# Moving the overflow block of a mixture of experts from the middle of the expert loop to its start

## The diff under test

The overflow loop moves on TensorE, VectorE, ScalarE and GpSimd from behind pair 15 to behind pair 1. The constants in its waits follow. The pair loops, which it had split in two, become one. On SyncE all fetches of overflow weights stand ahead of the fetches of pairs 2 and up; before, the first one did, and the others stood in the middle.

```diff
--- before.py
+++ after.py
@@ -1571,7 +1571,6 @@
             HJ = NJ // 2
             HC = [slice(0, C), slice(C, P)]
             NIT = NPR // NS
-            MID = NIT // 2
             wg_raw = [qkvT[:, NT, :], qkvT[:, NT + 1, :], xg[0][:], xg[1][:]]
 
             def first(p, n):
@@ -1582,32 +1581,24 @@
 
             @blk.sync
             def _(sp):
-                def fetch_over(v):
-                    e = sp.value_load(eov[0:1, ds(v, 1)], min_val=0, max_val=NE - 1)
-                    wait_alone(sp, s_od, v + 1)
-                    sp.dma_start(wup_x[:], up_p[:, ds(e, 1), :, :]).then_inc(s_oup, 16)
-                    sp.dma_start(wdn_x[:], dn_p[:, ds(e, 1), :, :]).then_inc(s_odn, 16)
-
-                def fetch_pairs(first_, last_):
-                    with sp.Fori(first_, last_) as i:
-                        for k in range(NS):
-                            p = NS * i + k
-                            wait_alone(sp, s_u, p + 1)
-                            for c in G2:
-                                fetch_up(sp, k, c, ds(p + NS + NPR * c, 1))
-                            wait_alone(sp, s_d, p + 1)
-                            for c in G2:
-                                fetch_down(sp, k, c, ds(p + NS + NPR * c, 1))
-
                 n_over = sp.value_load(nov[0:1, 0:1], min_val=0, max_val=NOV)
                 sp.sem_inc(s_od, 1)
                 with sp.If(n_over > 0):
-                    fetch_over(0)
-                fetch_pairs(0, MID)
-                with sp.If(n_over > 1):
-                    with sp.Fori(1, n_over) as v:
-                        fetch_over(v)
-                fetch_pairs(MID, NIT - 1)
+                    with sp.Fori(0, n_over) as v:
+                        e = sp.value_load(eov[0:1, ds(v, 1)], min_val=0, max_val=NE - 1)
+                        wait_alone(sp, s_od, v + 1)
+                        sp.dma_start(wup_x[:], up_p[:, ds(e, 1), :, :]).then_inc(s_oup, 16)
+                        sp.dma_start(wdn_x[:], dn_p[:, ds(e, 1), :, :]).then_inc(s_odn, 16)
+
+                with sp.Fori(0, NIT - 1) as i:
+                    for k in range(NS):
+                        p = NS * i + k
+                        wait_alone(sp, s_u, p + 1)
+                        for c in G2:
+                            fetch_up(sp, k, c, ds(p + NS + NPR * c, 1))
+                        wait_alone(sp, s_d, p + 1)
+                        for c in G2:
+                            fetch_down(sp, k, c, ds(p + NS + NPR * c, 1))
 
                 for j in range(NWJ):
                     if j >= NRAW:
@@ -1661,9 +1652,8 @@
 
                 pool.wait_ge(s_clear, NS + 1)
                 over_tokens(0)
-                with pool.Fori(1, MID + 1) as i:
-                    for k in range(NS):
-                        turn(i, k)
+                for k in range(NS):
+                    turn(1, k)
                 n_over = pool.value_load(nov[0:1, 0:1], min_val=0, max_val=NOV)
                 with pool.If(n_over > 0):
                     with pool.Fori(0, n_over) as v:
@@ -1675,7 +1665,7 @@
                                                      bounds_check=2 * T - 1, oob_is_err=False).then_inc(s_osto, 16)
                         wait_alone(pool, s_osto, 16 * v + 16)
                         over_tokens(v + 1)
-                with pool.Fori(MID + 1, NIT) as i:
+                with pool.Fori(2, NIT) as i:
                     for k in range(NS):
                         turn(i, k)
                 for k in range(NS):
@@ -1714,9 +1704,6 @@
                 tokens(0, 0)
                 for k in range(NS):
                     pair(0, k)
-                with act.Fori(1, MID) as i:
-                    for k in range(NS):
-                        pair(i, k)
                 n_over = act.value_load(nov[0:1, 0:1], min_val=0, max_val=NOV)
                 with act.If(n_over > 0):
                     with act.Fori(0, n_over) as v:
@@ -1726,7 +1713,7 @@
                         nc.scalar.activation(sil_x[:], ps_u[0][HC[0], 0:FE], ACT.Silu).then_inc(s_osil, 1)
                         act.wait_ge(s_od, v + 2)
                         nc.scalar.activation(ye_x[:, HF[0]], ps_y[HC[0], 0, :], ACT.Copy).then_inc(s_oy0, 1)
-                with act.Fori(MID, NIT - 1) as i:
+                with act.Fori(1, NIT - 1) as i:
                     for k in range(NS):
                         pair(i, k)
                 i, p = NIT - 1, NPR - NS
@@ -1784,9 +1771,6 @@
                 tokens(0, 0)
                 for k in range(NS):
                     pair(0, k)
-                with dve.Fori(1, MID) as i:
-                    for k in range(NS):
-                        pair(i, k)
                 n_over = dve.value_load(nov[0:1, 0:1], min_val=0, max_val=NOV)
                 with dve.If(n_over > 0):
                     with dve.Fori(0, n_over) as v:
@@ -1798,7 +1782,7 @@
                         nc.vector.tensor_copy(hT_x[:], ps_h[:, :, 0:C]).then_inc(s_ohx, 1)
                         dve.wait_ge(s_od, v + 2)
                         nc.vector.tensor_copy(ye_x[:, HF[1]], ps_y[HC[0], 1, :]).then_inc(s_oy1, 1)
-                with dve.Fori(MID, NIT - 1) as i:
+                with dve.Fori(1, NIT - 1) as i:
                     for k in range(NS):
                         pair(i, k)
                 i, p = NIT - 1, NPR - NS
@@ -1869,8 +1853,8 @@
                     down(k, p, landed(i))
 
                 def over(v):
-                    pe.wait_ge(s_x0, NS * MID + 1)
-                    pe.wait_ge(s_x1, NS * MID + 1)
+                    pe.wait_ge(s_x0, NS + 1)
+                    pe.wait_ge(s_x1, NS + 1)
                     wait_alone(pe, s_ogat, 16 * v + 16)
                     for j in range(NJ):
                         last = nc.tensor.transpose(ps_x[j // HJ][:, j % HJ, 0:C], xg_x[:, j:D:NJ], ident[0:C, 0:C])
@@ -1887,8 +1871,8 @@
                     last.then_inc(s_ohT, 1)
                     pe.wait_ge(s_ohx, v + 1)
                     pe.wait_ge(s_odn, 16 * v + 16)
-                    pe.wait_ge(s_y0, NS * MID)
-                    pe.wait_ge(s_y1, NS * MID)
+                    pe.wait_ge(s_y0, NS)
+                    pe.wait_ge(s_y1, NS)
                     for h in range(2):
                         for f in range(NJF):
                             last = nc.tensor.matmul(ps_y[HC[0], h, :], hT_x[:, f, :], wdn_x[:, f, HF[h]], start=f == 0, stop=f == NJF - 1)
@@ -1899,14 +1883,11 @@
                 turn_tokens(0, 0, 16)
                 for k in range(NS):
                     pair(0, k)
-                with pe.Fori(1, MID) as i:
-                    for k in range(NS):
-                        pair(i, k)
                 n_over = pe.value_load(nov[0:1, 0:1], min_val=0, max_val=NOV)
                 with pe.If(n_over > 0):
                     with pe.Fori(0, n_over) as v:
                         over(v)
-                with pe.Fori(MID, NIT - 1) as i:
+                with pe.Fori(1, NIT - 1) as i:
                     for k in range(NS):
                         pair(i, k)
                 for k in range(NS):
```

## The computation

```python
def _hierarchical_moe(xn, w_group_router, w_expert_router, w_up, w_down):
    ...
    gate = g_w * (e_w / jnp.sum(e_w, axis=-1, keepdims=True))
    expert = g_idx * EXPERTS_PER_GROUP + e_idx
    ...
    def expert_block(args):
        x_blk, e = args
        a, b = jnp.split(x_blk @ w_up[e], 2, axis=-1)
        return (jax.nn.silu(a) * b) @ w_down[e]

    yb = lax.map(expert_block, (xb, block_expert)).reshape(P, D)
    y = jax.ops.segment_sum(yb * buf_w[:, None].astype(yb.dtype), buf_tok, num_segments=N)
    return y.reshape(B, T, D)
```

## Where the time went without the edit

| | us |
|---|---|
| median of 3 runs | 1534.96 |
| lowest and highest | 1533.87, 1537.17 |
| profiled execution | 1533.87 |
| its span in the trace | 1532.1 |
| TensorE busy in it | 1254.3 (82%) |
| VectorE busy in it | 683.0 (45%) |
| ScalarE busy in it | 318.3 (21%) |
| chain that ended last, DMA of the up weights | 19% of the span |
| chain that ended last, TensorE up projection (L1838) | 9% of the span |

### Profiler output for the unedited kernel

One profiled execution on the slowest core, in us unless ns is written; L12 is line 12 of the kernel. 1 busy time (PEld: TensorE's weight loads), 2 busy tenths in 40 slices (PEclk: granted clock), 3 DMA queues, 4 the chain that ended last, 5 costly groups with the idle time before them and its releaser, 6 DMA issues. The chain is left out here.

```text
span 1532.1 us, 18395 instructions
## 1 busy us (share of the span) xinstructions
PE 1254.3 (82%) x6522; PEld 854.8 (56%) x6522; DVE 683.0 (45%) x904; ACT 318.3 (21%) x499; POOL 255.5 (17%) x409
## 2 busy tenths in 40 slices
PE   4999999986979797959950988878888877857997
PEld 3888888863869696848840333323333332325775
DVE  6498999966555545452346111111111111134554
ACT  5122122124232222232210100100111010022322
POOL 2000000041525345200001111111121111110111
PEclk7999999968999898979975999998999999887999
DMA  4212111000000000052146799999979999972331
GB/s 144 58 48 55 41 55 41 14 1 0 1 1 0 0 0 0 0 172 83 69 175 279 293 426 428 425 421 413 413 312 426 427 424 415 415 276 98 113 110 41
DMA packets 68044, 272.46 MB, mean 178 GB/s; under 512 B 11625, under 2 KB 38442, under 8 KB 51370
## 3 DMA queue, kind: packets, MB, share of 16 engines
q1 hardware_dynamic: 56096, 254.30, 41.7%
q0 software_dynamic: 9456, 16.80, 2.9%
q10 hardware_dynamic: 2458, 0.92, 0.3%
HBM read 264.12 MB, written 25.43 MB: 189 GB/s over the span
## 5 line engine op out<-in xcount | busy, mean ns | idle before, releaser
L1838 PE MATMUL ps_u<-wup,xgT 128*64 128x512 f32 x1024 | 257.4, 661 | 62.8 <-DMA wup<-in_w_up_dram 60.4
L1838 PEld LDWEIGHTS ps_u<-wup,xgT 128*64 128x64 f32 x1024 | 86.4, 151 | 232.4 <-issue 231.2
L92 PE MATMUL ps_b<-n_hi,wh 128*128 128x512 f32 x384 | 150.3, 391 | 6.1 <-DVEq L366 6.1
L92 PE MATMUL ps_b<-n_lo,wh 128*128 128x512 f32 x384 | 149.9, 390 | 0.0
L92 PE MATMUL ps_b<-n_hi,wl 128*128 128x512 f32 x384 | 149.9, 390 | 0.0
L1758 DVE TENSOR_TENSOR hb<-sil,ps_u 128x256 f32<-128x256 f32 x32 | 13.5, 421 | 301.8 <-ACT sil L1695 301.8
L92 PEld LDWEIGHTS ps_b<-n_hi,wh 128*128 128x128 f32 x384 | 72.5, 189 | 21.7 <-ACTq L40 6.5
L92 PEld LDWEIGHTS ps_b<-n_hi,wl 128*128 128x128 f32 x384 | 72.4, 189 | 15.2
L92 PEld LDWEIGHTS ps_b<-n_lo,wh 128*128 128x128 f32 x384 | 72.5, 189 | 14.9
L384 DVE SCALAR_TENSOR_TENSOR convT<-upad,vecT,convT 128x1024 f32 (+1 forms) x60 | 76.8, 1280 | 0.0
L1770 DVE COPY qkvT<-ps_y 128x512 f32<-128x512 f32 x32 | 22.1, 692 | 119.1 <-PE ps_y L1859 119.1
(11 more groups left out here) (398 smaller groups left out, 2209.2 us busy)
## 6 DMA issues: line engine op xcount, KB each, us to landing
wup<-in_w_up_dram SPq DMA_DIRECT2D x64, 2048.0 KB, 17.6
zT<-in_w_down_dram SPq DMA_DIRECT2D x32, 1024.0 KB
convT<-in_w_down_dram SPq DMA_DIRECT2D x32, 1024.0 KB, 20.0
wraw<-in_w_in_dram SPq DMA_DIRECT2D x25, 512.0 KB, 4.1
convT<-y_rows SPq DMA_DIRECT2D x16, 512.0 KB, 5.4
qkvT<-in_x_dram SPq DMA_DIRECT2D x8, 512.0 KB, 7.8
qkvT<-in_w_out_dram SPq DMA_DIRECT2D x8, 512.0 KB, 5.2
xr<-in_x_dram SPq DMA_DIRECT2D x8, 512.0 KB, 3.3
```

Of the source, the lines that this page charges most:

```text
L92: ins = nc.tensor.matmul(ps, lhs[a], rhs[b], start=first and k == 0, stop=last and k == 2)
L1838: last = nc.tensor.matmul(ps_u[k][HC[c], :], xgT[k][:, j, HC[c]], wup[k][c][:, j, :], start=j == 0, stop=j == NJ - 1)
```

## Timing with the edit

The edit cost 0.56% of the run time.

| | before | after |
|---|---|---|
| median (6 runs each) | 1535.6 us | 1543.82 us |
| lowest and highest | 1533.77, 1537.17 | 1542.22, 1547.06 |
| profiled execution | 1533.87 | 1544.42 |
| its span | 1532.1 | 1542.7 |

The changed kernel is slower: the ratio is 1.0056, with a 95% interval of 1.0042 to 1.0072. The forecast was 1536.4 us, within 1532.5 and 1540.5.

What follows compares the result with a forecast made beforehand. The prediction took the weight DMA as the bound: a 9.0 us hole goes away in the middle and one of about 10.5 us comes near the start, sum +1.5 us, giving 1536.4 us, between 1532.5 and 1540.5.

Steps and rivals of the forecast that it cites:

- the weight transfers bound the stage: Expert stage: weight DMA is the bound, the chain waiting about 24 us per pair of experts, DMA share 1.01 when undisturbed.
- The block near the start keeps the weights of pair 4 until 895.1 us: Behind pair 1: block starts at 871.7 us and, lasting 23.4 us, moves that issue from 879 to 895.1.
- Near the start the queue runs dry at 885.5 us: Before pair 4's weights: queue dry until 896.5 us, 11 us, about 10.5 with the block's own scatter taken off.
- A hole of 9.0 us goes away in the middle: Behind pair 15: DMA idle of 6.1 + 2.9 us between 1110 and 1130 us disappears, a gain of 9.0 us.
- The strongest way to slower: Early block: code loading or a late gather grows the hole to 14 us or more, 1540 us; slower had chance 0.25.
- the rival that the hole in the middle had kept the queue's rate up: Raised after the result: middle hole restores the rate (426 and 427 against 409 and 408 GB/s), lost by the change; no chance given.

## Afterwards

### Why the prediction was wrong

The main cause: near its start the expert stage has less work waiting in the DMA queue. When TensorE enters the overflow block behind pair 1, the slowest of the 16 DMA engines has about 18 us of weights left; behind pair 15 it has 24.6 us. The block keeps the next weights from being issued for about 23.4 us either way, and 1.0 us more passes until their first packets start. Behind pair 15 the new weights were issued (1122.3 us) before the slowest engine was done (1123.5), and the block cost about 1 us there. Behind pair 1 they were issued at 895.4 us and it was done at 889.6, and the end of the stage, which moves with that engine, moved with it: 1535.6 us became 1543.8.

- That the weight transfers bound the stage: right. Both traces have TensorE waiting for up weights ahead of most pairs, at a DMA share near 1.
- The block near the start keeps the weights of pair 4 until 895.1 us: right; they were issued at 895.4.
- Near the start the queue runs dry at 885.5 us and moves again 1.4 us after the issue, 10.5 us of idle time net: near, but the mean of 16 engines. Measured as a mean it was 8.8 us, from about 887.5 us on, and the first new packets started 1.0 us after the issue. The slowest engine was dry for 5.8 us until the issue and 6.8 until those packets. In the profiled execution the weights of pair 4 landed 7.8 us late, those of pair 6 8.8.
- A hole of 9.0 us goes away in the middle: this is the step that failed. The 9.0 us were read from the mean share, and taken for time on the path. But the engines do not keep step. Just ahead of that hole the landings of one pair's up weights were spread over 17.4 us, and behind it over 6.4: the hole was the leading engines' wait for the last one, which went on working. From the last landing of pair 15 to that of pair 20 the kernel took 83.0 us with the block between them, and 81.7 to 82.1 in the four traces with no block there (82.0 with the block left out altogether). Up to pair 31 that is made up again: 266.5 us with the block, 267.2 to 267.5 without. So the term was about 1 us and not 9.0; with the 10.5 us that the prediction had for the hole near the start, the sum would have been about +9.5 and not +1.5. Measured were +8.2.
- The strongest way to slower, that code loading or a late gather lengthens the early block to a hole of 14 us: the time did come out above the range, but not for that reason. From the block's first transpose to the next issue it was 23.3 us against 23.4, and the mean hole was 8.8 us.

Moving the block by one turn settles it. With the block behind pair 3 in place of pair 1, twelve pairs ahead of its old place, the kernel took 1536.84 us against 1536.16 for the kernel before on that chip (ratio 1.0009, 0.9999 to 1.002). By then the queue has fallen behind TensorE: pairs 0 and 1 find their weights landed when the stage begins, and from there a pair takes 12.7 us of TensorE where the last landing moves by 16 to 18 us. So the slowest engine had 24.3 us of weights left when that block began. From the other side, doubling the block's up projection in the middle (6.9 us more from its first transpose to pair 16) cost 6.1 us (ratio 1.004, 1.0017 to 1.0063): no slack is left there. Cutting it to an eighth near the start made that stretch 4.5 us shorter and took 3.7 us off, with intervals that leave 0.7 to 6.7.

The run with the block behind pair 3 also puts aside, as the main cause, the rival that the hole in the middle had kept the queue's rate up: its rate sank to 402 and 397 GB/s in the long stretch behind the block, about as low as in the changed kernel or lower, and its time rose by no more than 3.1 us. A little of the rival is seen in the landings. From pair 20 to 31 the last one moved by 183.5 and 183.4 us in the two kernels with a hole in the middle (the kernel before, and the one with the doubled projection), and by 185.2 to 185.8 in the four without. Those are single executions, and why it is so was not tried.

What stays open: in the profiled execution the end of the weights' landings is 9.4 us later. Of that 7.6 us come in the step across the hole, from pair 3 to 4; 1.0 us comes between pairs 4 and 6 and 0.9 us behind pair 15, and no run isolates these two. With the block's up projection cut to an eighth near the start the slowest engine was dry for only 1.3 us until the issue, and the kernel still took 4.9 us more than the kernel before (3.1 to 6.9), of which about 3.1 lie at the hole. Why the engines drift apart was not tried.

### What to carry to other kernels

In this DMA-bound loop a block of other work cost about 1 us as long as the slowest engine's queue outlasted it. So put such a block where the queue has fallen behind the compute, which was not so at the start of the loop here, and compare its length with the time from its start to the last landing of what is already issued. A mean DMA share below 1 was no measure of lost time (9.0 us of it cost 1, 8.8 us of it cost 8): look at when the last part of each transfer lands, with and without the hole. A hole in the middle of a trace should be checked by the pace across it before its removal is counted as a gain: here pairs 15 to 20 took 83.0 us with the hole, and pairs 10 to 15 without one 85.2.

### What the runs showed of the hardware

- The 16 DMA engines of one queue drift apart in a long stretch at full load: the landings of a pair's up weights lie 6.1 us apart at pair 2 and 18.9 us at pair 13, and a hole in which all catch up brings that back to 6.4. While they drift the mean rate falls from 427 to about 400 GB/s, with little effect on the pace of the last landing: from pair 20 to 31 it is 16.7 us a pair in the kernel before, at 416 to 427 GB/s, and 16.8 in the changed one, at 399 to 418.
- 3 MB of weights issued 0.8 us ahead of a gather of rows lengthened the wait for those rows: without them TensorE had its first rows at 835.79 us instead of 841.12, and the kernel took 5.3 us less.
- With most of the block's up projection taken out, TensorE ran two of its matmul records (1.04 us together) and other short pieces, with waits of 0.4 to 1.0 us between them, and its granted clock fell: 0.79 as the mean of the next 8 us, part at 1.2 GHz and the rest at 2.4 (1.00 in the same stretch with the full projection). The eight down matmul records took 5.19 us in place of 3.65, and of the 6.2 us taken out the stretch gave back 4.5.
